# Gate-weighted one-hots by one tensor-scalar per token, and eight bare tiles at the end of the first dense loop

**Profiler page.** The page is one execution under the profiler, slowest core; times in us unless marked ns, Lnnn a source line. Parts: engine busy times, 40 slices in busy tenths (PEclk is TensorE's granted clock), DMA queues, the critical chain, the costliest instruction groups (busy, mean ns, idle before and its releaser), DMA issues. The chain is left out here.

```text
span 3737.1 us, 42372 instructions
## 1 busy us (share of the span) xinstructions
PE 3103.5 (83%) x14243; PEld 2022.0 (54%) x14243; DVE 2652.2 (71%) x4877; ACT 684.3 (18%) x1717; POOL 1187.4 (32%) x951
## 2 busy tenths in 40 slices
PE   7978887986699999999847977786599888888884
PEld 3433774876466556555413454676566555555551
DVE  3797762797677868877775164488687788778877
ACT  1102000143111111111111042123311111111111
POOL 1531000093333333333332010047333433333342
PEclk8998898998799999999978998898899999999997
DMA  6544013023899999999987301303499999999996
GB/s 232 181 144 152 5 47 114 1 96 146 342 408 410 408 408 404 409 410 397 383 316 311 138 2 45 114 23 140 187 409 410 410 410 410 410 409 404 404 402 260
DMA packets 273379, 1000.98 MB, mean 268 GB/s; under 512 B 19885, under 2 KB 87143, under 8 KB 205343
## 3 DMA queue, kind: packets, MB, share of 16 engines
q0 software_dynamic: 78112, 553.68, 36.7%
q1 hardware_dynamic: 132672, 413.41, 28.8%
q10 hardware_dynamic: 62400, 31.46, 2.9%
HBM read 962.80 MB, written 35.68 MB: 267 GB/s over the span
## 5 line engine op out<-in xcount | busy, mean ns | idle before, releaser
L2133 POOL DMA_INDIRECT pages<-in_uv,pages x512 | 785.2, 1534 | 1359.9 <-DVEq L2189 1208.2
L2501 PE MATMUL banks<-h_chan,u_ring 128*128 128x256 f32 x4096 | 950.2, 386 | 186.3 <-DMA u_ring<-in_uT 132.0
L2501 PEld LDWEIGHTS banks<-h_chan,u_ring 128*128 128x128 f32 x4096 | 771.0, 192 | 441.5 <-DMA u_ring<-in_uT 260.9
L2198 DVE CUSTOM_DVE_ANT_0 pages<-pages,h_tok 128x1024 f32<-128x1024 f32 x512 | 611.9, 1220 | 162.0 <-DMA pages<-in_uv,pages 159.4
L2187 DVE SCALAR_TENSOR_TENSOR gain_row<-pages,gain_row 128x1024 f32<-128x1024 f32 x508 | 652.5, 1285 | 67.2 <-ACTq L2358 6.2
L2529 PE MATMUL banks<-mod_rows,h_chan 128*128 128x512 f32 x1024 | 475.7, 609 | 29.2 <-DVE h_chan L2021 29.2
L2529 PE MATMUL banks<-mod_rows,h_tok 128*128 128x512 f32 x1024 | 459.0, 593 | 3.0 <-DVE h_tok L2021 2.7
L2148 POOL TENSOR_SCALAR mod_rows<-c_rows,mod_rows 128x128 f32<-128x128 f32 x320 | 275.1, 877 | 272.8 <-ACTq L2338 196.3
L2529 PEld LDWEIGHTS banks<-mod_rows,h_chan 128*128 128x128 f32 x1024 | 198.9, 196 | 239.8 <-issue 234.1
L2529 PEld LDWEIGHTS banks<-mod_rows,h_tok 128*128 128x128 f32 x1024 | 194.8, 190 | 198.7 <-issue 191.6
L2353 ACT ACTIVATE pages<-pages 128x2 f32<-128x2 f32 x256 | 51.8, 202 | 1081.0 <-DVEq L2200 1080.1
(11 more groups left out here) (306 smaller groups left out, 2835.2 us busy)
## 6 DMA issues: line engine op xcount, KB each, us to landing
u_ring<-in_uT SPq DMA_DIRECT2D x256, 512.0 KB, 19.2
mod_rows<-in_uv SPq DMA_DIRECT2D x256, 512.0 KB, 19.5
pages<-in_ada_w SPq DMA_DIRECT2D x16, 2048.0 KB, 8.0
gate_grid<-pages SPq DMA_DIRECT2D x16, 2048.0 KB, 6.3
pages<-in_diff_w_qkv SPq DMA_DIRECT2D x12, 2048.0 KB, 17.4
pages<-in_peer_w_q SPq DMA_DIRECT2D x8, 2048.0 KB, 14.6
mod_rows<-gate_grid ACTq DMA_DIRECT2D x30, 512.0 KB, 32.8
cond<-gate_grid ACTq DMA_DIRECT2D x30, 512.0 KB, 34.1
```

The source lines that it names most:

```text
L2133: pool.indirect_dma_start(core.page(page_of[slot]), None, uv_tab, bass.IndirectOffsetOnAxis(ap=experts[:, at:at + 1], axis=0))\
L2198: dve.tensor_tensor_reduce(out=row_u, in0=row_u, in1=core.h[:, GATHERED[slot // SLOTS], :], scale=1.0, scalar=0.0, op0=ALU.mult, op1=ALU.a ...
L2501: last = pe.matmul(core.psum[:, 4 + i % G_RING, 0:DT], u_tiles[:, i % U_RING, d, :], core.hT[:, d, DENSE_TOKENS], start=(d == 0), stop=(d ...
```

**Timings so far.**

| what | value |
|---|---|
| median of 3 runs | 3733.17 us (3729.93 to 3736.06) |
| profiled execution | 3738.99 us, span 3737.1 us |
| mean granted TensorE clock | 0.936 |
| PE busy | 3103.5 us (83%) |
| VectorE busy | 2652.2 us (71%) |
| GpSimd busy | 1187.4 us (32%) |
| ScalarE busy | 684.3 us (18%) |
| moved by DMA | 1000.98 MB |

**Task.**

```python
def block(hb):
    q = (hb @ w_q).reshape(PEER_TOKEN_BLOCK, PEER_HEADS, 2, PEER_HALF)
    s = jnp.einsum('thpc,pnc->thpn', q, subkeys)
    s1, i1 = lax.top_k(s[:, :, 0], PEER_TOPK)
    s2, i2 = lax.top_k(s[:, :, 1], PEER_TOPK)
    cand = (s1[..., :, None] + s2[..., None, :]).reshape(
        PEER_TOKEN_BLOCK, PEER_HEADS, PEER_TOPK * PEER_TOPK)
    top_s, top_i = lax.top_k(cand, PEER_TOPK)
    e = (jnp.take_along_axis(i1, top_i // PEER_TOPK, axis=-1) * PEER_KEYS
         + jnp.take_along_axis(i2, top_i % PEER_TOPK, axis=-1))
    gate = jax.nn.softmax(top_s.astype(jnp.float32), axis=-1).astype(hb.dtype)
    act = jax.nn.gelu(jnp.einsum('thkd,td->thk', u_tab[e], hb), approximate=False) * gate
    return jnp.einsum('thk,thkd->td', act, v_tab[e])
```

**Patch.** In the first layer's loop every sixteenth tile is bare instead of every eighth, and so are all of the last eight; 113 pairs are planned into the loop instead of 112. The first one-hot factor is made token by token: a tensor-scalar compares the column numbers with the token's key and multiplies by its gate, with both as per-partition operands. The one-hot change acts in both layers.

```diff
-PACE = 8
+PACE = 16
+LAST_BARE = 8
...
     for n in range(E_TILES):
-        now = [pair] if pair < PAIRS and not (front and n % PACE == PACE - 1) else []
+        bare = front and (n % PACE == PACE - 1 or n >= E_TILES - LAST_BARE)
+        now = [pair] if pair < PAIRS and not bare else []
...
         dve.drain()
-        return hot, over(by_slot[:, 2, t:t + HOT_BATCH], shape, 2)
+        return hot
...
                 for n in range(first, last):
                     hot_room(dve, n)
-                    hot, gate = hot_batch(dve, hot_first, 0, n)
-                    dve.tensor_tensor(hot, hot, gate, ALU.mult)
+                    for t in range(n * HOT_BATCH, (n + 1) * HOT_BATCH):
+                        dve.tensor_scalar(hot_first[:, t % HOT_RING, :], columns, by_slot[:, 0, t:t + 1],
+                                          by_slot[:, 2, t:t + 1], ALU.is_equal, ALU.mult)
                     dve.drain().then_inc(hot_a, 1)
```

**Estimate beforehand.** VectorE's one-hot building was taken to bound the first block, TensorE and GpSimd the second, transfers what follows. 7 us a layer made 14 us saved; 6 us lost left 8 us faster: 3725 us, between 3707 and 3742.

**After the run.** Faster: a run takes 1.0% less time than it did.

| | before | after |
|---|---|---|
| median | 3734.61 us (3729.93 to 3739.61, 4 runs) | 3695.80 us (3693.39 to 3703.60, 4 runs) |
| profiled span | 3737.1 us | 3695.3 us |
| mean granted TensorE clock | 0.936 | 0.942 |
| GpSimd's one-hot instructions, 320 | 275.1 us, mean 877 ns | 201.5 us, mean 647 ns |
| VectorE busy | 2652.2 us | 2635.9 us |

The change makes the kernel 38.8 us faster; the ratio is 0.990, with an interval of 0.9887 to 0.9913.

The account below looks back on a forecast made before the run.

Parts of the forecast that it names:

- The first half of each stage: One-hot building, first block: sixteen batches give back 3 to 17 us of VectorE time, of which at most about 11 counts.
- The second half: One-hot building, second block: TensorE and GpSimd's quarter of the batches hold the pace, so 2 us is gained.
- The plan: End of the first layer's loop, last eight tiles bare: later dense addition, 6 us lost at the layer's end.
- the delay of the addition: End of first layer's loop: addition waits for one pair more, then four tiles of 3.67 us; 15 to 20 us later.
- The projection behind: After the addition: should wait less for its weights, as fewer gathers run against it; 6 us of delay remain.
- What follows the stages: Behind the one-hot building: bound by transfers, starts earlier by as much as is saved, 14 us for the two layers.

**Why the prediction was wrong.**

**The main cause, stated outright.** The change took 38.8 us off 3734.61 us, and the one-hots alone took 36.5 of them (3699.09 us against 3735.63). They did it in the two stages that build the gate grids, which shrank from 219.0 and 218.7 us to 203.4 and 201.5. About half of that is VectorE's own time, and about half is GpSimd, whose untouched instructions had been held up by VectorE's long passes: of the 32.8 us that the two stages lost, 14.0 came when only VectorE's batches were made shorter, and 15.7 when only GpSimd was released.

**The first half of each stage: forecast right.** The prediction gave the first block of tokens 5 us a layer, from a batch that falls from about 2.6 us to somewhere between 1.5 and 2.4. A batch took 2.14 us for its eight instructions away from GpSimd, about 2.3 with the drain, and the halves up to the turn shrank by 6.4 and 6.2 us. With one more instruction and drain in each batch, so that VectorE was busy as long as before, they were back at 114.0 and 113.9 us, against 113.7 before.

**The second half: the step that failed.** The prediction gave it 2 us a layer, because "TensorE and GpSimd's quarter of the batches hold the pace". Measured were 9.2 and 11.0 us. TensorE did hold the pace up to GpSimd's third batch of the half, and that part, in the second layer, shrank by only 0.4 us. From there on GpSimd's batches held it, but their time had been taken as fixed: that part went from 45.7 to 35.0 us. The trace of before had the sign: GpSimd's eight instructions took 4.99 us in the one batch that met few of VectorE's passes, and 8.18, 8.67 and 9.39 us in the three that ran beside them:

```profile
2610.89 4.99 POOL L2148 TENSOR_SCALAR mod_rows<-c_rows,mod_rows 128x128 f32<-128x128 f32 x8
2631.37 8.18 POOL L2148 TENSOR_SCALAR mod_rows<-c_rows,mod_rows 128x128 f32<-128x128 f32 x8 [15.49 <-PE banks L2489]
```

The first block had it too. The prediction read GpSimd's work there as one block of 81.32 us with 99 instructions; the row is cut off by the window it was read in, and the block goes on to 128 instructions in 106.2 us, 0.83 us each, beside VectorE's passes.

After the change the four batches took 4.73, 4.73, 4.73 and 5.53 us. That this is worth about 8 us a layer was shown by making the tensor-scalars take VectorE as long as the passes had: the second halves then took 97.2 and 96.9 us, against 105.3 and 105.0 before (the part from GpSimd's third batch on 37.1 us in the second layer), and the kernel 3715.02 us. Shown from the other side: with two long passes, the second over six of the eight tokens only, so that a batch took 2.39 us, GpSimd's last two batches were at 8.15 and 8.61 us again and the kernel took 3722.68 us. With eight short instructions a batch that read the gate as a second input, GpSimd's last two batches stayed at 5.17 and 5.96 us and the kernel took 3708.09 us, so two inputs alone do not hold GpSimd up; long passes with one input were not tried. The Trainium skill, page "SBUF — State Buffer", section "Who interferes with whom", says that a VectorE instruction with two SBUF inputs contends with a GpSimd instruction that reads SBUF. The trace agrees: in the batch of 9.39 us GpSimd's instructions had a median of 1.345 us, against 0.590 in the batch of 4.99 us, while VectorE's passes stayed at 1.23 us. For the prediction this rule bears on the half of the gain that it missed.

**The plan: a loss was forecast, and none was found.** The prediction let 6 us of a later dense addition reach the end of the layer. With the plan alone (the bare tiles moved, the old one-hots kept) the kernel took 3738.62 us, a ratio of 1.0005 (0.9993 to 1.0018), an interval that does not rule out 6 us; but the whole change, with the plan in it, took 3695.80 us, no more than the 3699.09 us of the one-hots without it. The step that failed is the delay of the addition. It was to come 15 to 20 us later, and it came 3.7 us later. The wait of VectorE for TensorE is there, at 11.89 us. But the pairs ahead of it went faster: with the plan alone VectorE had finished 115 pairs and the last gates at 1913.7 us, while before it had finished 114 pairs at 1921.7. The four pairs that had stood between the last gate (1889.8 us) and the addition took 32 us, of which 10.7 were spent waiting for their rows, and the transfers ran thin there. Time by stretches, of before and then of the plan alone (after the stretch and its length: busy us and instructions of PE, PEld, DVE, ACT and POOL, granted clock, DMA share and GB/s):

```profile
1880.00:1900.00 20.00, 11.22 (x22) 4.16 (x20) 18.51 (x24) 2.73 (x12) 5.62 (x4) 0.86 1.03 404
1900.00:1920.00 20.00, 0.00 (x0) 0.00 (x0) 8.75 (x12) 1.37 (x6) 5.93 (x5) 0.50 0.75 286
1920.00:1940.00 20.00, 0.00 (x0) 0.00 (x0) 18.27 (x22) 6.44 (x13) 7.91 (x5) 0.50 0.63 234
```

```profile
1880.00:1900.00 20.00, 14.79 (x35) 6.27 (x33) 6.28 (x9) 0.68 (x3) 4.30 (x3) 0.94 0.95 361
1900.00:1920.00 20.00, 14.02 (x25) 5.86 (x26) 11.83 (x16) 1.37 (x6) 6.38 (x4) 0.71 0.93 348
1920.00:1940.00 20.00, 6.70 (x16) 2.66 (x14) 12.45 (x16) 5.97 (x12) 3.04 (x2) 0.80 0.67 248
```

The forecast took the extra pair as an addition to the end of before, when it should have asked when 115 pairs are done. Why the transfers keep their rate longer under the new plan was read from the traces only and not isolated. The projection behind gave the 3.7 us back: it took 97.4 us instead of 101.4, where the prediction had let only a part come back. In that profile the stretch from the projection to the second grid stage was longer, at 434.3 us against 430.6; with the same plan and other one-hots it took 429.1 to 431.5 us, so this is not put down to the plan.

**What follows the stages: forecast right.** A stage that ends earlier moves the loop behind it whole: the second loop and the end took 1039.1 us before and 1038.0 us after.

**What stays open.** In the profiles 3.1 us lie ahead of the first grid stage, where no code was changed. The stage began at 738.1 to 739.3 us in the four kernels whose one-hots are made by short instructions, and at 742.0 to 742.8 us in the three with long passes. In the changed kernel VectorE's convolution near the start already began 2.7 us earlier. No experiment was made on it. The kernel whose passes were cut to 2.39 us a batch took 9 us more than had been expected. In its profile the first grid stage began 3.9 us later than in the changed kernel, and the stages took 213.1 and 210.6 us where 210 had been expected, 3.7 us together.

**What to carry to other kernels.**

Before costing an engine's new instruction stream, look at how long the same instruction of its neighbour takes beside the old stream and without it: a spread such as 4.99 to 9.39 us for eight equal GpSimd instructions is time that a change on VectorE can give back or take. Here, where GpSimd's output was on the path, short VectorE instructions with per-partition operands were better company for it than long passes over two tensors, even at the same VectorE time (3715.02 us against 3735.63). And where an order of work is changed, ask when the same amount of work is done under either order, rather than adding the moved piece to the old end.

**What the runs showed of the hardware.**

- Eight 128x128 float32 tensor-scalars with two per-partition operands went out in 2.14 us on VectorE, 0.27 us each, while one is recorded at a median of 341 ns; beside a busy GpSimd sixteen of them took 4.89 us, 0.31 us each.
- GpSimd's 128x128 tensor-scalar takes 590 to 600 ns when it is not held up. Beside 1.23 us VectorE passes it took a median of 1.345 us in one batch of eight and 1.124 us in another, while the passes did not lengthen.
- With 128x128 instructions of two inputs GpSimd was at 669 ns in the mean over the kernel, and it was VectorE that went from 0.27 us to 0.34 us an instruction beside it (sixteen in 5.40 us). In these runs which side paid depended on how long the instructions were, and not only on how many tensors they read.
